# A first mixer's values, rotation and tables beside its other stages, and a conditioning product in a joint mixer's projections

### What does this kernel compute?

```python
mod = c_act @ ada_w[l] + ada_b[l]
sh1, sc1, g1, sh2, sc2, g2 = [m[:, None, :] for m in jnp.split(mod, 6, axis=-1)]
h = x * (1.0 + sc1) + sh1
y = mixer(h)
x = _layer_norm(ALPHA * x + g1 * y, ln_g[l, 0], ln_b[l, 0])
h = x * (1.0 + sc2) + sh2
```

```python
z = h @ w_in
aq, af, ai, ag, bq, bk, bv = jnp.split(z, idx, axis=-1)
oa = _hgrn2(aq, af, ai, lb)
q, k = _rope(bq, cos, sin), _rope(bk, cos, sin)
ob = _swa(q, k, bv, sinks)
return jnp.concatenate([norm(oa) * jax.nn.silu(ag), ob], -1) @ w_out
```

### Which lines change?

Two parts.

*First mixer.* The stage of the values goes: class `ValuesByRows` cuts it into 8 pieces of which four are done in the gates' block and four beside levels 1 to 4 of the scores; the results are copied out at level 6. The rotation goes into the gates' block (class `Rope`, the body of the old function). The tables are made in `mod0` (class `RopeTables`, the body of the old function with its own loads), and `cos_sin` is kept in the first block. In the gates ScalarE's Exp goes ahead of the sigmoids.

*Third product.* `mod20` and `Opening` go. The sums of the first four groups stay in a tile `carry`, which becomes the joint mixer's `h`; ln11 collects and settles them and only then folds, modulates the context and splits it. The other eight groups are 32 pieces on `Beside`: 16 in the in-projection (behind the gate rows' steps), 8 in the values, 8 in the out-projection. Their columns are collected and settled in the joint mixer's head norm (groups 4, 5, 8, 9), its rotation (6, 7), and at the end of the out-projection (10, 11).

```diff
@@ project
+        sums = Sums(st, *hosted) if hosted else None
...
-                if opening:
-                    opening.fetch(sp, host, host.fetched + sum(quota))
...
+                    if sums:
+                        sums.settle(nc, dve)
-                elif host:
+                elif host and not rows:
...
                         if m >= 3:
                             next(form, None)
+                        if host:
+                            host.form(dve, quota[m])
...
+                if sums:
+                    pe.wait_ge(host.s_formed, len(host.pieces))
+                    sums.collect(nc)
@@ token_major
+            if host:
+                @block.gpsimd
+                def _(pool):
+                    host.fetch(pool, sum(quota))
...
+                    if host:
+                        host.form(dve, quota[k])
@@
+class ValuesByRows:
+    BESIDE_GATES, LOADS = 4, False
+    BESIDE_SCORES = {1: 1, 2: 1, 3: 1, 4: 1}
+    SPLIT_HI, SPLIT_LO = {1: (5,), 2: (6,), 3: (7,)}, {1: (4,), 2: (5,), 3: (6,), 4: (7,)}
...
+    def load(self, sp):
+        for k in range(4, KD):
+            self.ahead.fetch(sp, k, k % 4, self.s_lo)
+    def split_hi(self, act, k):
+        act.wait_ge(self.ahead.s_loaded[k % 4], 16 * (k // 4 + 1))
+        if k >= 4:
+            act.wait_ge(self.s_used, k - 3)
+        self.nc.scalar.activation(self.hi[:, k % 4, :], self.ahead.raw[:, k % 4, :], ACT.Copy).then_inc(self.s_hi, 1)
+    def split_lo(self, dve, k):
+        dve.wait_ge(self.s_hi, k + 1)
...
+    def multiply(self, pe, count):
+        half = self.n // 2
+        for k in range(self.piece, self.piece + count):
+            pe.wait_ge(self.s_lo, k + 1)
...
+    def scalar(self, act, n):
+        for k in self.SPLIT_HI.get(n, ()):
+            self.split_hi(act, k)
+        if n == 6:
+            self.take(act)
@@ layer_norm
-                if then and not sums:
-                    fold()
...
+                if then and not sums:
+                    fold()
+                    if then.beside:
+                        modulate_other()
                 dve.wait_ge(s_mean, 1)
...
+                if then and then.beside and not sums:
+                    lo_of_other()
                 dve.wait_ge(s_var, 1)
...
                     sums.settle(nc, dve)
                     fold()
+                    if then.beside:
+                        modulate_other()
...
+                if then and then.beside and sums:
+                    lo_of_other()
@@ modulation
+                if tables:
+                    tables.sync(sp)
-                for f in range(groups - done):
+                for f in range(groups):
...
+                if tables:
+                    tables.scalar(act)
...
+                if tables:
+                    tables.vector(dve)
                 dve.wait_ge(s_silu, 1)
@@ head_norm
+                for sums in hosted:
+                    sums.collect(nc)
...
                 dve.wait_ge(s_turned, tiles)
+                for sums in hosted:
+                    sums.settle(nc, dve)
@@ rope
+                turn.tensor(pe)
+                sums.collect(nc)
...
+                turn.vector(dve)
+                sums.settle(nc, dve)
@@ first_block
-        modulation(nc, "mod20", sources[1:], d["w_mod"][0], vec("b_mod_2")[:, 0:6 * KD], mods20, con("ident"),
-                   hosted=(sums20, opening))
@@ hgrn_gates
+            @block.tensor
+            def _(pe):
+                turn.tensor(pe)
+                side.multiply(pe, side.BESIDE_GATES)
...
+                side.split_hi(act, 0)
+                act.wait_ge(s_step, 1)
+                nc.scalar.activation(share[:], share[:], ACT.Exp).then_inc(s_exp, 1)
                 nc.scalar.activation(k, f, ACT.Sigmoid, scale=-1.0).then_inc(s_sig, 1)
...
+                for n in range(1, 5):
+                    side.split_hi(act, n)
                 act.wait_ge(s_clamped, 1)
                 nc.scalar.activation(g, f, ACT.Ln)
...
+                side.split_lo(dve, 0)
                 dve.wait_ge(s_sig, 2)
...
                 nc.vector.tensor_scalar(f, f, LN_MIN, None, ALU.max).then_inc(s_clamped, 1)
+                side.split_lo(dve, 1)
+                turn.vector(dve)
+                side.split_lo(dve, 2)
+                side.split_lo(dve, 3)
@@ even_mixer
-            token_major(nc, "ab_v", ahead_v, 5 * P, h, T, v)
...
-            rope_tables(nc, "tables", positions[:], inv_freq[:], cos[:], sin[:])
-            rope(nc, "rope", qk[:], perm[:], cos[:], sin[:])
@@ mixer_ab
+            host = Beside(nc, st, "host", o[:].rearrange("p (s i) h c -> p s i (h c)", s=2))
+            sums = {g: h[:, 2 * (g - 4):2 * (g - 4) + 2, :] for g in range(4, 8)}
+            host.add(d["w_mod"][0], silu20, sums, range(4, 8))
...
-                         (mask[:], d["window"])], following=ahead_v, rows=gates)
+                         (mask[:], d["window"])], following=ahead_v, rows=gates, host=host, quota=[0, 0, 0] + [1] * 12 + [2, 2])
...
+                token_major(nc, "ab2_v", ahead_v, H * (P + 1) + P, pair, 2 * T, v, host, [1] * KD)
...
+        project(nc, "ab2_out", ahead, KD, cat_pair, 2 * T, (), into=(x, mods[:, 2 * KD:3 * KD, :]), host=host, quota=[1] * KD,
+                hosted=(sums, *conditioning, range(10, 12)))
```

More of the change, by code:

```diff
@@ L187, in start, with project @@
             self.fetch(sp, m, m, None)
-def project(nc, name, weights, kc, rhs, t, segments, loads=(), into=None, host=None, quota=(), rows=None, following=None, opening=None):
+def project(nc, name, weights, kc, rhs, t, segments, loads=(), into=None, host=None, quota=(), rows=None, following=None, hosted=None):
     with Stage(nc, name) as st:
@@ L645, in _ @@
                         nc.scalar.activation(then.pair[0][:, k, 0:at], then.h[:, k, 0:at], ACT.Copy).then_inc(s_other_hi, 1)
+                if then and then.beside and not sums:
+                    hi_of_other()
                 for k in range(KD):
@@ L662, in _, with modulation @@
                         ins.then_inc(s_final, 1)
-def modulation(nc, name, sources, weights, bias, mods, ident, vectors=None, later=(), hosted=None):
+def modulation(nc, name, sources, weights, bias, mods, ident, vectors=None, later=(), tables=None):
     act_c, n = sources[0][0], mods.shape[2]
-    sums, early = hosted or ((), None)
-    done = len(sums)
     groups = 6 * D // 512
@@ L676, in modulation @@
     with Stage(nc, name) as st:
[L677 to L680 removed]
+        fresh = st.sb("weights", [P, 4, half, 512])
+        wt = [fresh[:, i] for i in range(4)]
+        s_loaded = [st.sem(f"loaded{r}") for r in range(4)]
         part_sum, pick = st.sb("part_sum", [P, 2, n, 512]), st.sb("pick", [P, n, n])
@@ L1098, in decayed_scores @@
         with nc.Block() as block:
-            if side:
+            if side and side.LOADS:
                 @block.sync
@@ L2374, in first_block @@
         ada_b = lambda layer: vec("ada_b")[:, layer * 6 * KD:(layer + 1) * 6 * KD]
-        modulation(nc, "mod0", sources, d["ada_w"][0], ada_b(0), mods, con("ident"), vectors, later)
+        modulation(nc, "mod0", sources, d["ada_w"][0], ada_b(0), mods, con("ident"), vectors, later,
+                   tables=((d["positions"], d["inv_freq"]), cos_sin[:, 0, :], cos_sin[:, 1, :]))
         with Stage(nc, "in00") as st:
@@ L2379, in first_block @@
             modulate(nc, "h00", h, pair, x, mods, 0, (0,), ahead)
-            even_mixer(nc, d, ahead, pair, x, mods, vec, con, host)
+            even_mixer(nc, d, ahead, pair, x, mods, vec, con, host, cos_sin)
         with Stage(nc, "in01") as st:
```

301 lines of the change are left out of this document (168 added, 133 removed).

### What did one profiled run look like?

The page is one execution under the profiler, slowest core; times in us unless marked ns, Lnnn a source line. Parts: engine busy times, 40 slices in busy tenths (PEclk is TensorE's granted clock), DMA queues, the critical chain, the costliest instruction groups (busy, mean ns, idle before and its releaser), DMA issues. The chain is left out here.

```text
span 3892.5 us, 35724 instructions
## 1 busy us (share of the span) xinstructions
PE 2976.8 (76%) x11860; PEld 1788.8 (46%) x11860; DVE 2294.5 (59%) x4982; ACT 1011.4 (26%) x2417; POOL 970.2 (25%) x874
## 2 busy tenths in 40 slices
PE   6758978998978778887777777777687666777776
PEld 1758977956756642332322322222266562223223
DVE  4567867865264686446655855555447578555554
ACT  1334524414243411111211111111243331111112
POOL 0000000000000223444444544444100035444441
PEclk9879989998889898999999999999988878999999
DMA  8505634662101239999999999999530129999996
GB/s 314 192 32 183 235 134 166 219 230 92 47 1 65 71 128 408 423 422 422 422 421 421 421 421 422 421 422 422 214 112 11 65 76 409 421 421 421 422 422 256
DMA packets 172243, 1053.67 MB, mean 271 GB/s; under 512 B 18956, under 2 KB 22668, under 8 KB 65216
## 3 DMA queue, kind: packets, MB, share of 16 engines
q0 software_dynamic: 119808, 838.91, 52.4%
q1 hardware_dynamic: 52288, 213.00, 15.3%
HBM read 1050.79 MB, written 1.05 MB: 270 GB/s over the span
## 5 line engine op out<-in xcount | busy, mean ns | idle before, releaser
L2310 PE MATMUL peer_fetch_summed<-peer_fetch_raw,peer_fetch_diag 128*128 128x512 f32 x3072 | 1439.3, 614 | 500.4 <-ACT peer_fetch_diag L2249 500.3
L2205 DVE CUSTOM_DVE_ANT_0 peer_fetch_raw<-peer_fetch_raw,peer_rows 128x1024 f32<-128x1024 f32 x768 | 940.1, 1225 | 842.1 <-DMA peer_fetch_raw<-in_peer_uv,peer_fetch_experts 841.5
L2310 PEld LDWEIGHTS peer_fetch_summed<-peer_fetch_raw,peer_fetch_diag 128*128 128x128 f32 x3072 | 565.5, 193 | 1364.6 <-ACT peer_fetch_diag L2249 777.0
L2115 POOL DMA_INDIRECT peer_fetch_raw<-in_peer_uv,peer_fetch_experts x768 | 858.6, 1118 | 1178.6 <-PE peer_fetch_summed L2310 1055.1
L2240 ACT ACTIVATE peer_fetch_gelu<-peer_fetch_score 128x2 f32<-128x2 f32 x384 | 78.1, 203 | 1616.6 <-DVE peer_fetch_score L2205 1616.6
L2249 ACT ACTIVATE peer_fetch_diag<-all_constants,peer_fetch_gelu 128x128 f32<-128x128 f32 x768 | 260.0, 386 | 0.1
L2030 POOL TENSOR_TENSOR peer_keys_lo<-peer_pick_wq_raw,peer_keys_hi 128x256 fp32r<-128x256 f32 x8 | 5.6, 730 | 868.7 <-ACT peer_keys_hi L1994 868.7
L120 PE MATMUL ffn_up_acc<-first_h_hi,ffn_up_hi 128*128 128x256 f32 x704 | 200.0, 284 | 27.6 <-DVE ffn_up_lo L1054 27.6
L120 PE MATMUL ffn_up_acc<-first_h_lo,ffn_up_hi 128*128 128x256 f32 x704 | 199.6, 284 | 0.0
L120 PE MATMUL ffn_up_acc<-first_h_hi,ffn_up_lo 128*128 128x256 f32 x704 | 199.6, 283 | 0.0
L807 POOL DMA_DIRECT2D first_h<-in_ada_w x48 | 25.6, 535 | 496.4 <-DVE first_kept L823 215.3
(11 more groups left out here) (561 smaller groups left out, 4762.7 us busy)
## 6 DMA issues: line engine op xcount, KB each, us to landing
in_up_raw<-in_w_up SPq DMA_DIRECT2D x88, 512.0 KB, 4.3
mod_weights<-in_ada_w SPq DMA_DIRECT2D x24, 1024.0 KB, 8.2
first_h<-in_ada_w POOLq DMA_DIRECT2D x48, 512.0 KB, 5.1
peer_fetch_next_raw<-in_w_mod SPq DMA_DIRECT2D x24, 1024.0 KB, 8.9
ffn_down_raw<-in_w_down SPq DMA_DIRECT2D x32, 704.0 KB, 6.6
peer_pick_wq_raw<-in_peer_wq SPq DMA_DIRECT2D x32, 512.0 KB, 3.3
peer_fetch_raw<-in_peer_uv,peer_fetch_experts POOLq DMA_INDIRECT x768, 18.7
in_in_raw<-in_ab_w_in SPq DMA_DIRECT2D x17, 512.0 KB, 5.5
```

The lines of the kernel that those rows point to most:

```text
L2115: nc.gpsimd.indirect_dma_start(raw[:, n % ring].rearrange("p c d -> p (c d)"), None, uv_rows, bass.IndirectOffsetOnAxis(index[:, i, e:e + ...
L2205: nc.vector.tensor_tensor_reduce(raw[:, n % ring, 0, :], raw[:, n % ring, 0, :], rows[:, i, :], 1.0, 0.0, ALU.mult, ALU.add, score[:, i, e ...
L2310: ins = nc.tensor.matmul(summed[:, i % 2, half, :], diag[:, n % dring, :], raw[:, n % ring, 1, half * 512:(half + 1) * 512], start=(e == 0 ...
```

### How fast was the old version?

| | us |
|---|---|
| runs before | 3891.91 median of 3 (3891.34 to 3898.37) |
| profiled execution, its own time | 3894.67 |
| its span, first to last instruction | 3892.5 |
| TensorE busy | 2976.8 (76%) |
| VectorE busy | 2294.5 (59%) |
| ScalarE busy | 1011.4 (26%) |
| POOL busy | 970.2 (25%) |
| mean granted clock of TensorE, of its full speed | 0.93 |

### What was predicted before the run?

No engine bounds the whole span; each stage costs its slowest chain. First mixer -15.8 us and conditioning -39.1 us, together -54.9 from a median of 3891.91, gave 3837 us, with 3822 to 3857 holding 8 in 10.

### Did it help?

The edit saved 1.8% of the run time.

The changed kernel took 3825.39 us (median of 4 runs, 3818.92 to 3829.74) beside 3892.68 us of the kernel before on the same chip: a ratio of 0.9823, 95% interval 0.9803 to 0.9843, or 67 us less. In five more runs, beside nine of the kernel before (3892.67 us), it took 3828.98 us: 0.9835 (0.9817 to 0.9853), 64 us less. Predicted were 3837 us in a range of 3822 to 3857, 55 us less: both medians lie in the range, near its lower end. The profiled execution took 3821.18 us, of which 3819.4 are its span.

What follows compares the result with a forecast made beforehand.

Steps and rivals of the forecast that it cites:

- Gates: First mixer's gates: with value pieces and rotation added, the stage ends near 20 us, +9.4 us.
- Scores: First mixer's scores: four splits in VectorE's full queue plus a quarter of TensorE's 1.2 GHz loss, +5.8 us, bounds 3.2 and 12.8.
- Tables in `mod0`: Rotation tables made in `mod0`: their 4 us hide in VectorE's free time; +1 us taken, bounds 0 and 4.
- Joint values: Joint mixer's values, 8 pieces: VectorE's idle time too small, ring of two gives 4.2 us per piece; +5 us, bounds 3 and 10.
- Joint in-projection: Joint mixer's in-projection, 16 pieces: fit in quiet chunks, come late in four with gate rows; +2.5 us, bounds 0 and 6.
- ln11, norm, rotation, out-projection: Layer norm and joint mixer stages: collecting column records and mods known last cost +7, +2.4, +1.5 and +2.8 us.
- The rule against it: POOL's transfers: VectorE holding the shared port pair blocks descriptor writes, so landings would stretch where VectorE becomes dense.
- the first mixer giving little (1): First mixer: TensorE at 1.2 GHz through gates and scores leaves only -7 us there, total 3846 us; chance 0.11.
- Landings of 8 us (2): Joint mixer's pieces land in 8 us, past the 7.0 seen, costing 14 us more: 3851 us; chance 0.10.
- The slower case (3): Joint mixer: landing waits ahead of splits hold up TensorE; outweighs the gain from 10.4 us landings, 3917 at 12; chance 0.05.
- That the product is only moved (4): Third product: 92 us of VectorE forming, none hidden, gives some 3908 us; no chance of its own, counted in the slower case (3).
- Case (5): Whole change better than forecast: TensorE at 2.4 GHz all through, 3824 us; chance 0.07.

Runs made afterwards that it cites:

- e2: Kernel before with the first mixer's part of the change alone: 3872.46 us, ratio 0.9952.
- e1: The changed kernel with both parts, run again without alteration: 3828.98 us, ratio 0.9835 to the kernel before.
- e3: Changed kernel with the first mixer put back as before, so the conditioning's part (third product) alone: 3847.18 us, ratio 0.9890.
- e9: Changed kernel with one added VectorE multiplication in each of the 14 joint in-projection chunks that form pieces: 3844.91 us, two runs.
- e5: Changed kernel with one slot in place of two for the joint mixer's pieces, so each landing comes late: 3889.28 us, ratio 0.9991.
- e4: Changed kernel with all eight pieces of the values in the gates' block and none beside the scores: 3832.13 us, ratio 0.9843.
- e6: Changed kernel with two of the values' pieces in the gates' block and six beside the scores: 3822.95 us, ratio 0.9834.
- e7: Changed kernel with POOL subtracting the context's lo part and VectorE scaling earlier in ln11, and two column groups behind the norm's transposes: 3822.49 us, ratio 0.9827.

### Why was the prediction right, and where its steps were off?

- **Where the gain comes from**: right. Alone the parts gave -20 us (-25 to -13 by the interval of the ratio) and -45 (-50 to -36) over whole runs, where -15.8 and -39.1 were predicted, and the stages that the diff names show it. Of the 9 to 12 us that were measured beyond the forecast, 4 lie in the first mixer's terms, 0.6 in the conditioning's, and the rest outside of both.
- **Gates** (+9.4): +10.6. VectorE's last split ended 15.5 us after the stage's start (16 predicted), and the clock was 0.75 and 0.69 there, between the two levels as assumed.
- **Scores** (+5.8, bounds 3.2 and 12.8): this step failed. It added a quarter of a loss that TensorE would have at 1.2 GHz, and hardly any came: +2.9, just below the lower bound, about the splits alone. At granted clocks of 0.81 to 0.92 VectorE bounded the stage, but for one wait of 0.92 us in e2. (By its own terms, 3.2 and a quarter of 9.6, the sum would be 5.6, not 5.8.)
- **Tables in `mod0`** (+1, bounds 0 and 4): none to be seen. The stage took 83.2 to 86.2 us in four profiles with them and 85.6 and 86.4 without.
- **Joint values** (+5, bounds 3 and 10): this step failed too. It took the landing seen beside the FFN, 5.0 us, and a chunk of 3.6 us; with 4.1 us a ring of two gives a piece every 3.7 us (half of 0.53 + 4.1 + 2.86), and the stage grew by 0.5 to 2.2 us, more in the two profiles in which a landing took 5.7 (e1, e3). The traces point to the DMA engines' load. Of the 14 landings of the earlier trace rows, the five beside the FFN's up-projection took 4.0 to 4.2 us, with the DMA engines 0.49 to 0.62 busy from issue to landing, and the nine beside its down-projection 4.6 to 7.0, at 0.61 to 0.99. In the changed kernel's joint mixer 27 landings at 0.81 or less took 3.8 to 4.9 us and one 6.1; four at 0.86 and more, the first two pieces of the in-projection and two later ones, took 5.7 to 7.5. The median of 5.0 was thus one of another load. No run varied the load by itself, so this is a reading and not a test.
- **Joint in-projection** (+2.5): +1.1. Landings of 4.3 us leave the ring enough time for a chunk of 6.3.
- **ln11, norm, rotation, out-projection** (+7, +2.4, +1.5, +2.8): +9.3, +3.4, +2.3, +3.5, each too small by 0.7 to 2.3 us and within its bounds. In ln11 and the norm the mis-sized term is the record: 0.11 to 0.17 us was read off a layer norm whose columns had a mean clock of 0.63, and at 0.50 a record takes 0.22 (6.96 / 32). 64 records took 11.1 us in ln11, the upper end of the price, so that VectorE waited 5.36 us and not 3, and 11.3 in the norm, where about 9 were taken. In rotation and out-projection a record took 0.12 and 0.11 us; there what hides beside the columns was taken too large.
- That the conditioning's sum came out to half a microsecond is thus luck in part: the two steps with landings were priced 4.8 us too high, columns and what they hold up 4.8 too low.
- **The rule against it**: it shows in e9 and hardly reached this change. All 32 issues in the joint mixer took 0.53 us, with VectorE 71 to 75% busy, since what VectorE does while POOL issues is a split or a multiply-add. How dense VectorE is does not decide it, as the prediction had it, but which operation runs.
- **Rivals**: the first mixer giving little (1) did not come: it gave 20 us, and its condition, TensorE at 1.2 GHz through gates and scores, was not met (0.69 to 0.75 and 0.81 to 0.92). Landings of 8 us (2) came singly (the longest took 7.5 us, and 8.2 in e1), not as the rule: medians are 4.1 to 4.4. The slower case (3) had the right mechanism, which e5 makes happen, but the landings were far from the 10.4 us from which it decides. That the product is only moved (4) falls: of 92 us of forming on VectorE, 2.7 show in the in-projection and the values. Case (5) named nearly the time measured (3824), but not by its cause: TensorE was not at 2.4 GHz all through.

### What carries over to other kernels?

Work put beside a stage is priced by the engine that bounds the stage: four products beside scores that VectorE bounds cost about four splits, at granted clocks of 0.81 and 0.92. Where products end a block they cost TensorE's time: four more lengthened the gates by 5.3 us (e4), two fewer shortened them by 4.3 (e6). A hosted stream costs little here while two things hold. Issue, landing and forming, divided by the slots of the ring, stay below the host's chunk; and the forming fits into what the engine has free in each chunk, also in those in which it does other work (e9). So the slots are counted before the engine time, and a landing read elsewhere is taken with its whole spread and with the load of the DMA engines that it had. What a moved stage leaves behind (columns to collect, settings that are now known last) is paid in small sums wherever a block waits for it, here 18.5 of the 61 us that `mod20` had taken.

### What did the hardware show that was not expected?

- POOL's issue of a transfer took 1.24 us instead of 0.53 beside a VectorE multiplication of 128 x 2576 by a constant, and ended 0.12 us after it; beside VectorE's splits and multiply-adds it took 0.53.
- In the other direction VectorE's operations of one input were slowed by POOL's subtractions in e7: one of the context's modulations took 0.81 us beside them and 0.41 ahead of them.
- The same norm in the first mixer took 9.9 us at a granted clock of 0.89 to 0.90 and 12.2 to 13.1 at 0.63 to 0.64, from one profile to the next and with the same instructions in it. That is 2 to 3 us, beside the 4.3 that e6 gained in its gates.
